# Order of the last two query tiles in prompt attention: tile 0 and then tile 2, in place of tile 2 and then tile 0

### What is the reference?

```
def nsa_prompt(qg, kv, gates, cmp_k, cmp_v, slopes):
    ...
    o_cmp, p_cmp = cmp_attend(qg, pos, kc, vc, slopes)
    idx, ok = select_blocks(p_cmp, pos, T)
    ...
    o_slc, o_win = lax.map(one_block, ...)
    return nsa_merge(gates, o_cmp, unblock(o_slc), unblock(o_win), qg.dtype)

def nsa_sample(qg, kv_new, gates, past, win_buf, cmp_k, cmp_v, slopes):
    ...
    rows = jnp.concatenate([past, kv_new[:, :, :4].astype(past.dtype)], axis=1)
    kc = compress(rows[:, :, 0], *cmp_k)
```

### What does the change do?

The last two entries of the order of query tiles are exchanged. The pipeline, the buffers and the counts that the waits use follow from that order.

```
-    order_qt = (1, 3, 5, 7, 6, 4, 2, 0)
+    order_qt = (1, 3, 5, 7, 6, 4, 0, 2)
     SU = [(qt, gp) for qt in order_qt for gp in range(2)]
     NSU = len(SU)
```

### Where does the old version spend its time?

How to read it: one execution, slowest core, us unless ns; L and a number is a source line. 1 busy time by engine, 2 the same in 40 slices (tenths; PEclk the granted TensorE clock), 3 DMA queues, 4 the chain that set the end, 5 groups by cost and what they waited for, 6 DMA issues and landing times.

```text
span 1932.5 us, 25754 instructions
## 1 busy us (share of the span) xinstructions
PE 1840.7 (95%) x10406; PEld 1492.5 (77%) x10406; DVE 730.0 (38%) x1631; ACT 545.9 (28%) x1230; POOL 495.5 (26%) x435
## 2 busy tenths in 40 slices
PE   7999999988999799999989999999999999999996
PEld 5888887855555477776768788888888888888885
DVE  5232211556766465556330353202321232223224
ACT  3311211367877644444320420000000000000002
POOL 3222122334444321222212332222222222222222
PEclk9999999979999899999989999999999999999999
DMA  4011232060000385767441101111111111111112
GB/s 140 22 44 50 69 69 65 2 200 6 4 4 7 128 302 208 277 208 251 158 164 44 45 23 44 44 44 44 44 43 36 41 43 41 40 43 44 44 56 88
DMA packets 117934, 156.01 MB, mean 81 GB/s; under 512 B 21792, under 2 KB 102344, under 8 KB 109560
## 3 DMA queue, kind: packets, MB, share of 16 engines
q1 hardware_dynamic: 108600, 87.25, 14.9%
q0 software_dynamic: 9216, 67.11, 9.8%
HBM read 143.11 MB, written 15.42 MB: 82 GB/s over the span
## 4 chain that ended last, share of the span: by engine, by line
PE 67%; DVE 4%; issue 4%; POOL 2%; DMA 2%; ACT 1%; POOLq 0%; DVEq 0%; ACTq 0%
PE PS L290 43%; PE PS L1957 7%; PE PS L1751 4%; PE PS L1766 4%; PE PS L1779 3%; DMA Z<-in_cache_nsa_kv,idx 2%; PE PS L1967 1%; POOL X L508 1%; PE PS L1975 1%; PE PS L2090 1%; PE PS L2125 1%; POOL Z L1611 1%; PE PS L2022 0%; DVE Z L2272 0%; PE PS L457 0%
## 5 line engine op out<-in xcount | busy, mean ns | idle before, releaser
L290 PE MATMUL PS<-Z,ring 128*128 128x258 f32 x1152 | 258.2, 380 | 0.0
L290 PEld LDWEIGHTS PS<-Z,ring 128*128 128x128 f32 x1152 | 218.0, 189 | 32.8
L2594 ACT ACTIVATE Z<-PS 128x516 f32<-128x516 f32 x80 | 48.1, 601 | 640.9 <-PE PS L290 640.9
L290 PE MATMUL PS<-hT,ring 128*128 128x258 f32 x960 | 215.4, 381 | 1.3 <-DVE hT L529 1.3
L290 PEld LDWEIGHTS PS<-hT,ring 128*128 128x128 f32 x960 | 181.3, 189 | 29.2 <-DVE hT L529 1.5
L248 POOL TENSOR_TENSOR Z<-ring 128x512 f32<-128x512 f32 x36 | 46.5, 1293 | 592.8 <-PE PS L290 586.3
L290 PE MATMUL PS<-Z 128*128 128x258 f32 x832 | 187.1, 380 | 1.3 <-ACT Z L2508 1.3
L2619 DVE TENSOR_TENSOR Z<-PS,Z 128x516 f32<-128x516 f32 x96 | 66.8, 696 | 312.0 <-PE PS L290 312.0
L290 PEld LDWEIGHTS PS<-Z 128*128 128x128 f32 x832 | 157.4, 189 | 25.1 <-issue 1.3
L290 PE MATMUL PS<-hT,Z 128*128 128x258 f32 x640 | 145.9, 380 | 0.0
L290 PEld LDWEIGHTS PS<-hT,Z 128*128 128x128 f32 x640 | 121.1, 189 | 18.4
(11 more groups left out here) (393 smaller groups left out, 2899.8 us busy)
## 6 DMA issues: line engine op xcount, KB each, us to landing
ring<-in_w_ff_up SPq DMA_DIRECT2D x32, 512.0 KB, 5.2
ring<-in_w_ff_down SPq DMA_DIRECT2D x32, 512.0 KB, 4.0
ring<-in_w_in SPq DMA_DIRECT2D x9, 1024.0 KB, 5.2
X<-in_x_prompt SPq DMA_DIRECT2D x8, 1024.0 KB, 8.2
srow<-in_state_nsa_win SPq DMA_DIRECT2D x16, 256.0 KB, 5.9
out_y_prompt<-X SPq DMA_DIRECT2D x8, 512.0 KB
out_win_sample<-in_state_nsa_win SPq DMA_DIRECT2D x1, 4088.0 KB
out_kv_prompt<-Z SPq DMA_DIRECT2D x8, 256.0 KB, 2.0
```

Of the source, the lines that this page charges most:

```text
L290: last = nc.tensor.matmul(M.PS[:, bank_of(M, n, e) + c, 0:CW], a[:, k, :], b[:, k, c * CW:(c + 1) * CW], start=e in (M1, M2, M5) and k == ...
L2594: nc.scalar.activation(halves(place(*tiles(n), e)), bank_view(M, n, e), ACT.Relu if e == M4 and kinds[n] == "up" else ACT.Copy).then_inc(s ...
```

### What were the times without the change?

| what | us |
|---|---|
| median of three executions | 1930.23 (1928.67 to 1932.1) |
| the profiled execution, its time and its span | 1934.2, 1932.5 |
| TensorE busy in it | 1840.7 (95%) |
| TensorE starts tile 4 pair 0, pair 1 | 598.19, 615.32 |
| TensorE starts tile 2 pair 0, pair 1 | 631.07, 642.13 |
| TensorE starts tile 0 pair 0, pair 1 | 651.87, 657.98 |
| TensorE ends its last value product of prompt attention | 662.86 |
| TensorE starts the first convolution of sampling (L1957) | 679.58 |

### What happened to the run time?

About level: a run takes 0.23% more time than it did.

With tile 0 and then tile 2 at the end the kernel took 1938.07 us, before 1932.57 us (medians of 20 executions each); the ratio is 1.0023, 95% interval 1.0014 to 1.0031. In a second comparison on one chip it was 1936.53 us (12 executions) against 1933.57 us (31): 1.0014, 1.0003 to 1.0026. So the change costs 4.4 and 2.7 us by these ratios; the medians differ by 5.5 and 3.0 us.

The account below looks back on a forecast made before the run. TensorE was taken to set the pace, with GpSimd's weighting and queue setting the waits. Attention 1 us and gathers 3 us made 4 us off, less about half a microsecond for the clock: 1926.7 us, range 1921.5 to 1932.

Parts of the forecast that it names:

- the waits inside attention: Last attention units: about 2 us of TensorE waiting before the second tile-0 pair and 3.5 us before tile 2.
- the clock behind them: TensorE in the new waits: half a microsecond or so allowed for a chance that its clock falls.
- What was to pay for them: Attention: 3.8 us less score work in tile 4's pairs, plus vanished waits and slow TensorE stretch at the end.
- the old waits: Short tile-0 pairs before the change: TensorE waits of 1.27 and 1.21 us, expected to vanish.
- 1 us shorter, give or take 3: Whole attention part: the net of the new waits and what pays for them.
- The gather: Start of sampling: first gather about 2.7 us earlier, first transpose's 2.05 us wait gone, later gathers earlier; 2.5 to 4 us gained.
- strongest rival: Before tile 2: exposed softmax 3 us longer and clock down to half, some 1934.5 us; chance of slower 0.14.

### Why was the prediction wrong?

The forecast was 1926.7 us, a gain of 3.5 us on the 1930.23 us that three executions of the kernel before had given; the kernel became slower by 2.7 to 4.4 us (ratios 1.0014 and 1.0023). Another 2.3 us of the distance from 1926.7 to the measured 1938.07 us are not the change's: the median of twenty executions of the kernel before is 1932.57 us.

**The main cause.** The scores of a unit (one query tile, one pair of heads) are computed two units ahead, so with tile 2 last its scores, reads and exponentials fall into tile 0's two pairs, which have only three blocks each to hide them behind. VectorE and ScalarE work in the order of their queues, and there the weights and the weighting of the next unit stand behind the reads and exponentials of tile 2. TensorE therefore waits 3.42 us before tile 0's second pair and 4.69 us before tile 2, and runs at a lower clock behind that: the end of prompt attention takes 70.64 us in place of 64.67. With the weights ahead of the score reads on VectorE alone the waits were 2.45 and 2.47 us and the ratio to the kernel before 1.0003; with ScalarE's weighting ahead of its exponentials as well they were 0.17 and 2.58 us, the part 65.09 us and the ratio 0.9988, against 1.0014 for the unedited change on the same chip. On the order before, by the code, these edits would move no instruction, so the comparison with it is a fair one.

The Trainium skill, page "TensorE: Matmul & The Clock Gate", section "Architectural detail: the array is 16× 32×32, not 1× 128×128", says that the queues of ScalarE and VectorE are strictly first in, first out. The runs agree: with the change VectorE made tile 0's weights at 633.75, behind tile 2's reads, though what they need was there at 629.86, and when only the places of instructions in the two queues were changed the wait went from 3.42 to 2.45 to 0.17 us.

**The step that failed: the size of the waits inside attention, and of the clock behind them.** The forecast saw the waits and their place ("about 2 us" before the second tile-0 pair, "3.5 before tile 2"), but put 5.5 us where 8.1 were. It set the reads of tile 2's scores by their number, four chunks of up to 1.3 us each, against 6.5 us of TensorE work, and named no time at which they can begin. In the trace the last two of the four chunks are read only as their scores come: from the third chunk's score on, 2.3 us of reads, 0.7 us for the weights and 1.6 us for GpSimd make 4.8 us to TensorE's start, of which the last scores and one value product cover 1.4. Before tile 2 the same chain runs with GpSimd's 2.9 us in place of 1.6, and the wait is 4.69 us. The forecast also missed ScalarE, which had its half of the weighting behind six exponentials and would have held TensorE up even with a free VectorE: with VectorE's weights moved alone, 2.45 us of the first wait remained.

**What was to pay for them.** 3.8 us less score work in tile 4's pairs was nearly right: they are 3.5 us shorter. But the scores were moved and not removed, and their reads and exponentials went with them. In tile 4's pairs, with over 15 us of TensorE work each, TensorE idled 2.3 us in all while it carried them; in tile 0's, with 6.6 us of work each, they made the two long waits. Nor did the old waits all vanish: the 1.21 us before the last pair came back as 1.09 us before the new last pair. The forecast of "1 us shorter, give or take 3" became 6.0 us longer. The waits were 3.7 us longer than forecast (9.2 with that one, in place of 5.5), and the lower clock took 3.7 us where half a microsecond stood: together 6.9 us, about the whole distance from the forecast for this part, half a microsecond shorter with the clock, to the 6.0 us.

**The clock.** Half a microsecond was set aside. The granted clock was 0.78 over tile 0's second pair and tile 2's first, so part of that time was spent at the lower of the two levels, 1.2 GHz in place of 2.4. They kept TensorE busy for 17.7 us (8.22 + 9.47), their twins with the same work at full clock for 14.0 us (6.58 + 7.41): 3.7 us. Before, one unit of tile 0 lost 1.5 us so (4.87 against 3.38 us). The net price of some 2.2 us is a second effect of the same waits: with the first wait down to 0.17 us the clock stayed at 1.00 in tile 0's second pair. (TensorE's busy time grew by only 1.0 us in all, as the rest of the work shows 1.2 us less of it; why, no run shows.)

**The gather.** The forecast had the gather that the first sampling transpose waits for start earlier and its wait go, and the gathers after it move up, for 2.5 to 4 us. The mechanism was right, the size too large. (The forecast calls the gather at 658.10 the last one ahead of sampling; it is the first of sampling's own.) It starts 2.9 us earlier against the end of attention (forecast 2.7), and the first sampling transpose no longer waits for it. But the way to the first convolution became only 1.8 us shorter in one profile of the change and 0.5 in another, not 2.5 to 4. The wait moved to the fourth gather, which the kernel can't issue until a buffer is read and whose rows TensorE takes up 7.1 us later (670.39 to 677.47); in all TensorE waited 7.2 us for the first four gathers in one profile of the change and 8.4 in the other, in place of 9.1. The DMA engines were busy for 0.98 of this stretch before and 0.95 after, which leaves an earlier start little room to help; that this is the reason was not tested. With the first gathers held back by 2.7 us against the end of attention the kernel took 1939.32 us (ratio 1.0026, interval 1.0013 to 1.0040) and the way to the first convolution 15.8 us, between the 14.7 and 16.0 us of the unedited change, so what the early start is worth stays open.

**The sum.** 6.0 us lost in attention less 0.5 to 1.8 us won at the start of sampling gives 4.2 to 5.5 us; 1.0023 and 1.0014 of 1933 us are 4.4 and 2.7 us. The rest of sampling, 0.9 and 3.3 us longer in the two profiles of the change, is not in this sum; whether any of it belongs to the change stays open. The forecast had named this outcome as its strongest rival, an exposed softmax 3 us longer than expected together with the lower clock, and priced it at 1934.5 us, 4.3 us above the time it started from: that is what happened, at about that price.

### What carries over to other kernels?

In a software pipeline the order of the tiles decides which unit carries whose work. A short unit in front of a long one has to carry the long one's scores and softmax, so a good tail tapers down, and work that is "moved off" a long unit must be priced in the unit that receives it. Where a wait's releaser is a short instruction, follow it back through its engine's queue: here the 1.6 us instruction of GpSimd stood behind reads on VectorE that it did not need, and moving the weights ahead of them added no work. Add up the idle time before a change and ask whether the clock will hold through the new waits; here it added about 2 us to the 5 us of idling.

### What did the runs show that was not expected?

- TensorE's clock fell behind shorter waits than the new ones, too: with both weightings moved, TensorE waited 2.58 us, ran 1.09 us at full speed, waited 1.02 us, and its next eight transposes took 1.94 us in place of 1.09; the unit's granted clock was 0.85. So the edits that took back the loss did not take back all of the clock.
- The start of tile 4, up to which all six programs are the same, lay between 594.9 and 598.9 us in the six profiles, and the sampling stretch with tile 2 last between 267.3 and 269.9 us. Single spans differ by as much as the effect looked for. The lengths of stages inside a span repeat better, but not to the digit: the attention part with the same order and waits took 70.64, 70.39 and, with the gathers held back and a lower granted clock, 71.95 us.
